# RWKV pairs: the two masked Gram copies for the Horner steps are made by GpSimd beside the substitution, not by VectorE

**Profile.** The page is one execution under the profiler, slowest core; times in us unless marked ns, Lnnn a source line. Parts: engine busy times, 40 slices in busy tenths (PEclk is TensorE's granted clock), DMA queues, the critical chain, the costliest instruction groups (busy, mean ns, idle before and its releaser), DMA issues.

```text
span 1909.9 us, 19022 instructions
## 1 busy us (share of the span) xinstructions
PE 1640.0 (86%) x6896; PEld 853.2 (45%) x6896; DVE 759.3 (40%) x1357; ACT 399.6 (21%) x589; POOL 137.9 (7%) x151
## 2 busy tenths in 40 slices
PE   6899999999997999999699999992877877778772
PEld 3376667666773445444344444452333333333330
DVE  5777777777764556565700000023011001110013
ACT  3333223322312342423200000011111111111111
POOL 0000000000000202010100000001000000000001
PEclk9899999999998999999799999995889888898886
DMA  4302220210104141322022223615899999999994
GB/s 127 99 17 85 88 77 14 84 33 22 30 4 121 34 132 60 104 88 67 22 77 77 77 77 85 253 38 227 306 403 398 399 396 399 406 398 397 400 385 143
DMA packets 144189, 317.61 MB, mean 166 GB/s; under 512 B 8986, under 2 KB 117756, under 8 KB 131356
## 3 DMA queue, kind: packets, MB, share of 16 engines
q1 hardware_dynamic: 136524, 291.41, 42.0%
q0 software_dynamic: 7584, 25.70, 3.9%
q10 hardware_dynamic: 48, 0.07, 0.0%
HBM read 289.30 MB, written 27.85 MB: 166 GB/s over the span
## 4 chain that ended last, share of the span: by engine, by line
PE 69%; DMA 18%; DVE 7%; issue 2%; ACT 2%; SPq 1%; POOL 1%; DVEq 0%; POOLq 0%; ACTq 0%
PE bank L1466 66%; DMA arena<-in_w_e 16%; PE bank L1570 1%; DVE ymT L1086 1%; PE bank L1533 1%; DVE arena L1026 1%; DVE arena L1285 1%; DVE arena L1219 0%; DMA ring<-in_w_in 0%; DVE arena L1264 0%; SPq L455 0%; DMA arena<-in_x 0%; DVE arena L1221 0%; DVE arena L1196 0%; PE bank L1711 0%
## 5 line engine op out<-in xcount | busy, mean ns | idle before, releaser
L1466 PE MATMUL bank<-arena,ymT 128*64 128x512 f32 (+2 forms) x2816 | 552.5, 488 | 67.6 <-DMA arena<-in_w_e 58.0
L1466 PE MATMUL bank<-hT,ring 128*128 128x512 f32 x1312 | 592.2, 600 | 14.8 <-DMA ring<-in_w_in 11.3
L1466 PEld LDWEIGHTS bank<-arena,ymT 128*64 128x64 f32 (+1 forms) x2816 | 284.9, 171 | 320.2 <-issue 299.0
L1466 PEld LDWEIGHTS bank<-hT,ring 128*128 128x128 f32 x1312 | 243.5, 191 | 299.8 <-issue 284.3
L1466 PE MATMUL bank<-arena 128*64 128x128 f32 (+4 forms) x1144 | 202.1, 385 | 40.3 <-DVE arena L1230 12.3
L1427 DVE COPY ymT<-bank 64x512 f32<-64x512 f32 x32 | 22.2, 693 | 460.6 <-PE bank L1466 460.6
L1466 PEld LDWEIGHTS bank<-arena 128*64 128x64 f32 (+2 forms) x1144 | 124.2, 177 | 127.4 <-issue 65.2
L1466 PE MATMUL bank<-ymT,ring 128*128 128x512 f32 x256 | 111.2, 592 | 0.0
L840 ACT ACTIVATE ymT<-bank 64x512 f32<-64x512 f32 x32 | 19.0, 593 | 425.1 <-PE bank L1466 425.1
L1307 DVE TENSOR_TENSOR arena<-arena,bank 128x512 f32<-128x512 f32 x8 | 5.5, 689 | 252.9 <-PE bank L1466 252.9
L1466 PE MATMUL bank<-const,ymT 64*128 64x64 f32 x128 | 27.9, 298 | 77.5 <-DVE ymT L1421 51.8
(11 more groups left out here) (299 smaller groups left out, 1357.5 us busy)
## 6 DMA issues: line engine op xcount, KB each, us to landing
arena<-in_w_e SPq DMA_DIRECT2D x96, 2048.0 KB, 15.7
ring<-in_w_in SPq DMA_DIRECT2D x82, 512.0 KB, 3.8
xs_d<-ygT SPq DMA_DIRECT2D x25, 512.0 KB, 6.2
ymT<-xs_d POOLq DMA_DIRECT2D x34, 256.0 KB, 11.4
arena<-acs_d SPq DMA_DIRECT2D x4, 2048.0 KB, 7.4
ring<-in_w_mamba_o SPq DMA_DIRECT2D x16, 512.0 KB, 3.7
xs_d<-ymT POOLq DMA_DIRECT2D x32, 256.0 KB, 7.9
ring<-in_w_rwkv_o SPq DMA_DIRECT2D x8, 512.0 KB, 3.7
```

The costliest lines, as they stand in the source:

```text
L1466: return T.matmul(dst, lhsT, rhs, start=start, stop=stop, skip_group_check=True)
```

**Timings so far.**

- time, median of 3 runs: 1920.8 us (1915.31 to 1922.94)
- the profiled execution: 1911.48 us, span 1909.9 us
- TensorE matmul busy: 1640.0 us, 86% of the span
- VectorE busy: 759.3 us, 40%
- GpSimd busy: 137.9 us, 7%
- mean granted TensorE clock: 0.935 of full speed
- chain that ended last: TensorE 69%, DMA 18%, VectorE 7%
- copy into `bm[0]`, L1058, 8 times: median 1.218 us, from 93.5 to 535.2 us
- copy into `bm[1]`, L1071, 8 times: median 1.217 us, from 99.4 to 541.2 us

**Task.**

```python
def step(state, inp):      # S_t = S_{t-1} (diag(w_t) + a_t b_t^T) + v_t k_t^T ;  y_t = S_t r_t
    r_t, w_t, k_t, v_t, a_t, b_t = inp
    sa = jnp.einsum('bhvk,bhk->bhv', state, a_t)
    state = (state * w_t[:, :, None, :] + sa[..., None] * b_t[:, :, None, :]
             + v_t[..., None] * k_t[:, :, None, :])
    return state, jnp.einsum('bhvk,bhk->bhv', state, r_t)
```

**Change tried.** VectorE no longer writes `bm[0]` and `bm[1]`. GpSimd writes both, back to back, once the eight Gram parts are masked, VectorE has signalled the small blocks (the first `cut_ready` of the pair), and TensorE has read the copies of the pair before (`nt_mm`). The signals keep their count and order.

```diff
@@ GpSimd, pair(c, first, more)
                 low_rank_columns(1, c)
+
+                pool.wait_ge(gram_ready, c * 8 + 8)
+                pool.wait_ge(cut_ready, c * 3 + 1)
+                if not first:
+                    pool.wait_ge(nt_mm, c * 5)
+                for s in range(STEPS):
+                    nc.gpsimd.tensor_tensor(bm[s], gb[:, :, 0:2, :], step8[s], ALU.mult).then_inc(cut_ready, 1)
                 if more:
                     products(c + 1, False)
@@ VectorE, pair(c, base, first, more)
                 V.tensor_tensor(small, compact.unsqueeze(2).broadcast_to([P, 8, BASE, BASE]), pick_rows, ALU.mult).then_inc(cut_ready, 1)
-                V.tensor_tensor(bm[0], gb[:, :, 0:2, :], step8[0], ALU.mult).then_inc(cut_ready, 1)
                 link(V.tensor_copy(sol, pick_init))
                 dve.wait_ge(nt_mm, c * 5 + 1)
@@
                                     ALU.mult).then_inc(ginit_ready, 1)
-                V.tensor_tensor(bm[1], gb[:, :, 0:2, :], step8[1], ALU.mult).then_inc(cut_ready, 1)
                 if not first:
                     tail_variance(c - 1, link)
```

**Forecast.** The prediction took TensorE to set the time of the eight RWKV pairs. Six middle pairs losing about 1.5 us each and two about 1, 11 to 13 us in all, gave 1932 us, range 1918 to 1946.

**Effect.** The kernel needs nearly the same time, 0.38% more.

The changed kernel took 1924.39 us (median of 20 runs, 1920.23 to 1930.21), beside 1915.91 us for the kernel before on the same chips (20 runs, 1911.0 to 1922.94). The medians lie 8.5 us apart. The ratio of the two is estimated at 1.0038, with a 95% interval of 1.0027 to 1.005: 7 us slower, between 5 and 10. The profiled execution took 1920.23 us.

A forecast was written before the change was run, and what follows sets the result against it.

The forecast's parts named there:

- the sum: Over the eight RWKV pairs: six middle pairs lose about 1.5 us each, first and last about 1, together 11 to 13.
- the mechanism: In the RWKV pairs: GpSimd's copies hold up VectorE's small SBUF products, so the block copy comes late and TensorE stops.
- the wait behind GpSimd's second copy: In a pair's substitution: VectorE loses about 2.1 us there, after about 0.8 behind the first copy.
- The first copy's removal gives nothing: Ahead of the substitution: taking 1.22 us off VectorE only lengthens its 0.19 us wait for TensorE's spread small block.
- exclude each other: VectorE and GpSimd products with both inputs in SBUF: a 128x8 product taking 0.15 us took 2.21 beside GpSimd's.
- the expansion to block-diagonal form is 2.8 us late, the block copy 1.6: VectorE after the substitution: expansion 2.8 us late; less the removed second copy's 1.22, the block copy is 1.6 late.
- An earlier block copy buys nothing, a later one stops TensorE: At the copy of the transposed blocks: TensorE's projection step ends about when half the copy is out, slack under 0.1 us.
- Six middle pairs lose 1.5 us each, the first and last about 1: RWKV pairs: about 1.5 us each in six; about 1 in first and last, which have less VectorE work in between.
- Nothing later takes it back: After the RWKV pairs: the loss of 11 to 13 us stays, since the expert stage starts when this work is done.
- slower by over 0.5%: Whole kernel: outcome given chance 0.56, beside 0.38 for within 0.5% and 0.06 for faster by over 0.5%.

**Why the prediction was right in its mechanism and too large in its sum.**

The main cause of the slowdown: GpSimd's masked copies stop VectorE's additions in the substitution, which read two inputs from SBUF, until the GpSimd product has ended. The first two additions take 0.97 and 2.02 us instead of 0.22 and 0.21, 2.56 us more per pair. VectorE's copy of the transposed blocks (the block copy) comes 1.43 us later for it, and TensorE waits for that copy. With GpSimd's copies left in place and nothing but the term of those additions moved to PSUM, they took 0.21 and 0.20, the period of a pair (from one pair to the next) fell from 64.52 to 62.86 us (63.08 in the kernel before), and the kernel took 0.9983 of the time before (0.9968 to 0.9998) instead of 1.0038 (1.0027 to 1.005).

The step that failed is the sum; the mechanism held. The forecast of 1932 us was 1920.8 for the kernel before plus 11.2, with 11 to 13 for the eight pairs (six at about 1.5, two at about 1). The kernel before measured 1915.9 over 20 runs, 4.9 less. The eight pairs lost 9.8 us in the two traces: 8.6 in the six middle ones, 0.88 in the first, and 0.29 in the last, where about 1 had been put. The medians differ by 8.5. Within a middle pair the term that was too large is the wait behind GpSimd's second copy, put at 2.1 us and measured at 1.81.

Point by point, a pair's times counted from the start of the product that makes its small blocks:

- **The first copy's removal gives nothing, as VectorE then waits for TensorE to spread the small block.** Right. VectorE's idle time there grew from 0.19 to 1.33 us, by 1.14 of the 1.22 that were taken away. In the kernel before the second copy began at 478.27 and the next instruction at 479.41, 0.08 ahead of its end; so a removed copy returns 1.14.
- **VectorE's and GpSimd's products with both inputs in SBUF exclude each other.** Right for those, and shown by the kernel with the term moved to PSUM. The Trainium skill states it too: "SBUF — State Buffer", section "Who interferes with whom", says that a VectorE instruction with two SBUF inputs contends with a GpSimd instruction that reads SBUF, and that the later one is blocked for the whole of the other. This case's traces agree: a 128x48 addition that takes 0.21 us alone took 2.02.
- **VectorE loses 0.8 us behind the first copy and 2.1 behind the second; the expansion to block-diagonal form is 2.8 us late, the block copy 1.6.** Right in kind, about a tenth too large. The losses are 0.75 and 1.81, the expansion is 2.57 late, and with 1.14 from the second copy's removal the block copy is 1.43 late. GpSimd's two products took 4.66 us, where the prediction had put 4.9. Behind the second, VectorE lost less than a whole GpSimd product, because its addition was issued about 0.35 us after that product had begun.
- **An earlier block copy buys nothing, a later one stops TensorE.** The second half is right: 1.43 us later made the pair 1.44 longer; with GpSimd's copies placed behind the substitution it came 0.53 later and the pair was 0.51 longer, and with only the first copy on GpSimd 0.75 later and 0.77 longer. The first half is a little off. With almost no copies at all the block copy came 0.54 us earlier and the pair was 0.22 us shorter. The prediction gave TensorE a slack of under 0.1 us and had VectorE wait for TensorE at both ends of the stretch. In the kernel before VectorE had no idle time ahead of the block copy in a steady pair, and TensorE's products of the masked Gram matrices, which read that copy, started 0.13 us later and took 0.10 longer than with almost no copies: there it was TensorE that waited.
- **Six middle pairs lose 1.5 us each, the first and last about 1.** The middle ones lost 1.43 or so each, 8.6 in all. The last is where the pairs' sum was mis-sized most: from the start of its small-block product to the first GpSimd product of the Mamba groups it lost 91.82 - 91.53 = 0.29 us. There VectorE has no next pair's columns to shift, so before the change its block copy waited 0.52 us for TensorE, and part of the delay filled that wait. The prediction had seen that VectorE has less to do there and did not look how long it then idled. The first pair lost 0.88 us from its small-block product on. That makes 9.8 us, against 11 to 13; the upper 2 us of that had no term behind them at all. The two profiled spans differ by less, 8.7 us, as the trace after the change reached the first pair's small-block product 1.7 us sooner, ahead of anything that was changed; what made that difference is not known. The block copy of the last pair before the change:

```profile
543.69 1.29 DVE L1080 COPY arena<-bank 128x512 f32<-128x512 f32 x2 [0.52 <-PE bank L1570]
```

- **Nothing later takes it back.** Right: from the first to the last GpSimd product of the Mamba groups both profiled runs take 314 us (314.24 and 313.95), and from there to the end 969.6 and 970.6.
- **The forecast of 1932 us** stood on 1920.8 us, the median of three runs. Twenty runs give the kernel before 1915.9, so 4.9 of the 7.6 us of miss are in the starting value. The loss itself was forecast at 11.2 us and measured at 8.5 by the medians, 7.3 by the ratio (5 to 10). More than half of the chance lay on "slower by over 0.5%"; it was slower by 0.38%.

Of the 2.44 us per pair that the change takes off VectorE, 1.14 became a wait for the small block and 1.14 would have brought the block copy forward, of which 0.22 is worth anything. A gain of about 1.3 us in six pairs was to be had; the additions' standing still cost 2.56 per pair against it.

Left open: whether the 0.9983 of the kernel with the term in PSUM is wholly this gain. Six times 0.22 us make 1.3 us. That kernel's median lies 5.1 us under that of the kernel before, and the ratio makes 3.3 of it, with an interval from 0.4 to 6.1, which holds the 1.3.

**What to carry to other kernels.**

Before work goes from VectorE to GpSimd, look at what VectorE does in the microseconds in which GpSimd will run, and where its inputs lie: short dependent instructions with two SBUF inputs can stand still until a GpSimd product has ended, however small they are (2.02 us here for an addition of 0.21). Where the two must overlap, put VectorE's PSUM reads there, or write one operand of the chain to a free PSUM bank. And price the removal first: in this stretch, where TensorE sets the pace of the pair, 2.44 us less on VectorE were worth 0.22.

**What the hardware showed beyond expectation.**

- A VectorE TENSOR_SCALAR of 128x8 with one tensor input, input and output in SBUF, stood still as well: 1.85 us instead of 0.17 with GpSimd's copies placed behind the substitution, until GpSimd's first product ended. A TENSOR_REDUCE that ran into the start of the same product (481.91 to 482.59, GpSimd from 482.07) kept its 0.68 and didn't hold GpSimd up either (4.69 us for its two products), and the copies out of PSUM kept their 1.27. So "two inputs in SBUF" is not the whole condition. The Trainium skill's page "SBUF — State Buffer", section "Who interferes with whom", says that tensor_scalar can use both ports of VectorE and then contends with GpSimd, and that tensor_reduce never does. The trace agrees on the first with 1.85 us; on the second it has only this reduction, which had begun before GpSimd's product.
- Between two GpSimd products issued back to back a waiting VectorE addition gets in (it ended at 481.35, GpSimd's first product at about 481.27), and GpSimd doesn't lose by it: 4.66 us for the two, 4.65 for two such products in the Mamba groups before the change.
- Some pairs took 1.7 us longer, one in each of the two traces (64.78 instead of 63.1 before, 66.19 instead of 64.5 after). In both the granted clock of that stretch was 0.97 of full speed instead of 1.00, as it stood at 0.50 (1.2 GHz) for 3.4 us of it: from 264.6 to 268.0 before, from 330.3 to 333.7 after; 3.4 us at half speed give up the 1.7. The comparisons above take pairs without it.
